# Two-layer diffusion trunk: constant products around the router's logits, the first tile ranked early, the first gating inside the planning of passes

### Which function is being tuned?

```python
# DEPTH 2, D_MODEL 1024, SEQ 256, CTX_LEN 256, N_EXPERTS 8, TOP_K 2, D_FF_EXPERT 3584
# an even layer, then the odd layer: latent attention and differential attention, out-projection,
# RMSNorm, gate, residual; then RMSNorm, shift and scale, and the experts:
def swiglu(h, w_gate, w_up, w_down):
    return (jax.nn.silu(h @ w_gate) * (h @ w_up)) @ w_down

def moe_swiglu(h, w_router, w_gate, w_up, w_down):
    logits = (h @ w_router).astype(jnp.float32)
    top_val, top_idx = lax.top_k(logits, TOP_K)
    top_w = jax.nn.softmax(top_val, axis=-1)
    gates = jnp.sum(jax.nn.one_hot(top_idx, N_EXPERTS, dtype=jnp.float32) * top_w[..., None], axis=-2)
    gates = gates.astype(h.dtype)
    out = jnp.zeros_like(h)
    for e in range(N_EXPERTS):
        out = out + gates[:, e:e + 1] * swiglu(h, w_gate[e], w_up[e], w_down[e])
    return out
```

### What does the change do?

Seven constant products instead of four stand ahead of the first tile's logits, four instead of two behind them, one ahead of the second tile's logits and three behind those, before the end of the phase. The first tile's logits get a signal of their own, and VectorE copies and ranks them right after it has normed the second tile, before it scales that tile's second half out of PSUM; the second tile is ranked after the end of the phase as before. The first gating multiply moves from behind the whole planning to behind the loop over `tries`; it waits there for the up products and the SiLU that it reads. The definitions of `add_pass`, `gate_block` and `sum_block` move up unchanged.

```diff
             def wait_oout():
+                keep_busy(6, 7)
+                route_logits(0).then_inc(S("logits"), 1)
                 keep_busy(6, 4)
-                route_logits(0)
-                keep_busy(6, 2)
 
             out_proj("oout", o_out, LATS, "on2", [xn_l[:, n, :] for n in range(2)], wait_oout)
+            keep_busy(6, 1)
             route_logits(1).then_inc(S("logits"), 1)
+            keep_busy(6, 3)
             phase_over(pe, "omix")
...
-            scale_columns(32, cols2[:, 48:56], "on2_scale")
-            mixed("o1", "on2", LATS, 2, lambda n: 2 * n + 2, 24, lambda t: fT[:, :, (t - 2) * P:(t - 1) * P],
-                  [xn_l[:, n, :] for n in range(2)], False)
-            phase_over(v, "omix")
-
-            v.wait_ge(*nth("logits", 1))
-            link(v.tensor_copy(logit[:], ps[:, 4, 0:16].rearrange("p (t e) -> p t e", t=2)))
-            for t in range(2):
+            def ranks(t):
+
+                v.wait_ge(*nth("logits", t + 1))
                 l = logit[:, t, :]
                 p0, p1 = (pair[:, n, :].rearrange("p (e j) -> p e j", e=8) for n in range(2))
-
+                link(v.tensor_copy(l, ps[:, 4, 8 * t:8 * t + 8]))
                 link(v.tensor_tensor(p0, bcm(l, 8), bch(l, 8), ALU.is_gt))
...
+
+            scale_columns(32, cols2[:, 48:56], "on2_scale")
+            mixed("o1", "on2", LATS, 2, lambda n: 2 * n + 2, 24, lambda t: fT[:, :, (t - 2) * P:(t - 1) * P],
+                  [xn_l[:, n, :] for n in range(2)], False, between=lambda n: ranks(0) if n == 1 else None)
+            phase_over(v, "omix")
+            ranks(1)
+
             signal(v.tensor_scalar(sel[:], rank[:], 1.5, None, ALU.is_lt), "selected")
...
+            def gated(s):
+                v.wait_ge(*nth("moe_read", s.end("u")))
+                for g in s.blocks:
+                    v.wait_ge(*nth("m_silu", s.count(g.b)))
+                    if s.i:
+                        v.wait_ge(*nth("m_tr", STEPS[s.i - 1].count(g.b)))
+                    gate_block(g, s.c, s.u_bank(g.b))
+
+            gated(STEPS[0])
             nth_try = C("iota")[:, 0:TRIES]
             link(v.tensor_tensor(tried_before, bch(nth_try, TRIES), bcm(nth_try, TRIES), ALU.is_gt))
...
-                if s:
-                    v.wait_ge(*nth("moe_read", s.end("u")))
-                    for g in s.blocks:
-                        v.wait_ge(*nth("m_silu", s.count(g.b)))
-                        if prev:
-                            v.wait_ge(*nth("m_tr", prev.count(g.b)))
-                        gate_block(g, s.c, s.u_bank(g.b))
+                if i and s:
+                    gated(s)
```

More of the change, by code:

```diff
@@ L2434, in _, with add_pass, gate_block, sum_block @@
                 link(v.tensor_copy(gate_tried[:, :, to], gate_in[:, :, at]))
+            def add_pass(t, done, banks=slice(6, 8)):
+                v.wait_ge(*nth("m_sc", done))
+                m2 = moe[:, t, :].rearrange("p (a b) -> p a b", a=2)
+                v.tensor_tensor(m2, m2, ps[:, banks, :], ALU.add).then_inc(S("m_acc"), 1)
+            def gate_block(g, c, bank):
+                n = g.cols(c)
+                v.tensor_tensor(hrow[:, g.b, 0:n], msil[:, g.b, 0:n], ps[:, bank, 0:n], ALU.mult).then_inc(S("m_h"), 1)
+            def sum_block(g, c, bank, to):
+                for o in range(g.strips):
+                    y = to[g.rows, g.group, g.ys * o:g.ys * o + g.ys]
+                    more = ps[g.size * o:g.size * o + g.size, bank, 0:g.ys]
+                    ins = v.tensor_copy(y, more) if c == 0 else v.tensor_tensor(y, y, more, ALU.add)
+                ins.then_inc(S("m_y"), 1)
+            def gated(s):
[6 more added lines that the diff above has]
+            gated(STEPS[0])
             nth_try = C("iota")[:, 0:TRIES]
@@ L2459, in keys_of @@
                 return lambda t, i: loop_key[:, t, bass.ds(at, 1)], lambda t: loop_gate[:, t, bass.ds(at, 1)]
[L2461 to L2476, removed]
             for s in STEPS + [None]:
```

### Where does the old version spend its time?

The page is one execution under the profiler, slowest core; times in us unless marked ns, Lnnn a source line. Parts: engine busy times, 40 slices in busy tenths (PEclk is TensorE's granted clock), DMA queues, the critical chain, the costliest instruction groups (busy, mean ns, idle before and its releaser), DMA issues.

```text
span 2438.2 us, 40429 instructions
## 1 busy us (share of the span) xinstructions
PE 2192.5 (90%) x17837; PEld 1306.2 (54%) x17837; DVE 831.9 (34%) x1676; ACT 425.7 (17%) x808; POOL 0.2 (0%) x4
## 2 busy tenths in 40 slices
PE   3999688885899999898967788999999999999896
PEld 2445577773546888765846443433333345655633
DVE  1320675767553222317235534111110111222212
ACT  2220221214432221313214310000000000000000
POOL 0000000000000000000000000000000000000000
PEclk8999799997899999999988787999999999999998
DMA  9252131322001333130330136989999999988875
GB/s 342 106 207 89 45 131 37 111 101 69 1 1 36 103 104 104 61 121 20 104 141 34 52 121 269 408 344 370 405 355 407 354 398 410 403 323 292 330 306 201
DMA packets 160515, 476.39 MB, mean 195 GB/s; under 512 B 8292, under 2 KB 34389, under 8 KB 147925
## 3 DMA queue, kind: packets, MB, share of 16 engines
q1 hardware_dynamic: 160341, 473.80, 51.7%
HBM read 472.73 MB, written 1.05 MB: 194 GB/s over the span
## 4 chain that ended last, share of the span: by engine, by line
PE 61%; DVE 7%; issue 1%; ACT 1%; DMA 1%; DVEq 0%; ACTq 0%
PE ps L1284 22%; PE ps L1294 11%; PE ps L1076 10%; PE ps L781 4%; PE ps L1093 3%; PE ps L718 3%; PE ps L1258 2%; PE ps L1250 2%; PE ps L1098 1%; PE ps L1046 1%; PE ps L1181 1%; PE ps L995 1%; PE ps L1021 1%; PE ps L770 1%; DVE mem L2475 0%
## 5 line engine op out<-in xcount | busy, mean ns | idle before, releaser
L1284 PE MATMUL ps<-mem 128*32 128x256 f32 (+3 forms) x4352 | 411.2, 412 | 11.4 <-DVE mem L2469 6.2
L1284 PEld LDWEIGHTS ps<-mem 128*32 128x32 f32 (+1 forms) x4352 | 183.2, 118 | 214.3 <-issue 150.4
L1294 PE MATMUL ps<-mem 128*32 128x256 f32 (+1 forms) x2240 | 271.1, 465 | 0.8 <-issue 0.8
L1462 ACT ACTIVATE mem<-ps 128x512 f32<-128x512 f32 (+7 forms) x276 | 148.6, 539 | 686.3 <-PE ps L718 291.5
L718 PE MATMUL ps<-const,mem 128*128 128x128 f32 (+3 forms) x853 | 150.8, 319 | 115.8 <-DVEq L2197 24.6
L1076 PE MATMUL ps<-r,r 128*128 128x512 f32 x1056 | 239.7, 389 | 1.5 <-DVEq L339 1.5
L718 PEld LDWEIGHTS ps<-const,mem 128*128 128x128 f32 (+3 forms) x853 | 114.5, 163 | 206.2 <-issue 140.9
L1076 PEld LDWEIGHTS ps<-r,r 128*128 128x128 f32 x1056 | 198.1, 188 | 43.5 <-DVEq L339 2.3
L2469 DVE TENSOR_TENSOR mem<-mem,ps 128x256 f32<-128x256 f32 (+2 forms) x56 | 27.2, 518 | 478.1 <-PE ps L1284 478.0
L1294 PEld LDWEIGHTS ps<-mem 128*32 128x32 f32 (+1 forms) x2240 | 107.9, 121 | 152.4 <-issue 124.2
L1284 PE MATMUL ps<-mem,const 128*64 128x512 f32 (+1 forms) x768 | 146.8, 540 | 0.0
(11 more groups left out here) (288 smaller groups left out, 2105.0 us busy)
## 6 DMA issues: line engine op xcount, KB each, us to landing
mem<-in_o_exp_gate SPq DMA_DIRECT2D x112, 1024.0 KB, 11.5
mem<-in_o_exp_up SPq DMA_DIRECT2D x112, 1024.0 KB, 13.9
mem<-in_o_exp_down SPq DMA_DIRECT2D x112, 1024.0 KB, 13.3
mem<-in_e_mod_w SPq DMA_DIRECT2D x12, 2048.0 KB, 13.0
mem<-in_o_mod_w SPq DMA_DIRECT2D x12, 2048.0 KB, 9.2
mem<-in_e_ffn_gate SPq DMA_DIRECT2D x11, 1024.0 KB, 5.4
mem<-in_e_ffn_up SPq DMA_DIRECT2D x11, 1024.0 KB, 7.9
mem<-in_e_w_in SPq DMA_DIRECT2D x5, 2048.0 KB, 17.8
```

Source lines behind the costliest of these rows:

```text
L1284: ins = pe.matmul(ps[g.size * s:g.size * s + g.size, bank, 0:cols], xs[:, k, g.slots], w[:, kk, cols * s:cols * s + cols], start=(k == 0), ...
L1294: ins = pe.matmul(ps[g.size * o:g.size * o + g.size, bank, 0:g.ys], turned[:, g.b, j, g.size * s:g.size * s + g.size], w[:, f, g.ys * o:g. ...
L1462: return act.activation(dst, src, ACT.Copy)
```

### What were the times without the change?

| | before |
|---|---|
| median of 3 runs | 2440.3 us (2440.09 to 2445.69) |
| the profiled execution's own time, its span | 2440.06 us, 2438.2 us |
| mean granted TensorE clock | 0.944 |
| TensorE matmul busy | 2192.5 us (90%) |
| TensorE weight load busy | 1306.2 us (54%) |
| VectorE busy | 831.9 us (34%) |
| ScalarE busy | 425.7 us (17%) |
| read from memory | 472.73 MB, 194 GB/s over the span |

### Faster or slower?

About level: a run takes 0.28% less time than it did.

The kernel after takes 2432.65 us (median of 9 runs, 2430.41 to 2439.22) against 2439.3 us (9 runs, 2434.89 to 2445.69) for the kernel before: a ratio of 0.9972 with a 95% interval of 0.996 to 0.9984, some 6.7 us, 0.28%.

A forecast was written before the change was run, and what follows sets the result against it. TensorE was taken to bound this part. The first gating's 4.8 and 1.7 us, together 6.5, with the front's minus 0.7, gave 5.8 to 6.5 us gained: 2434.0 us, range 2430.5 to 2437.5.

The forecast's parts named there:

- the front: Constants around the logits and ranking, ahead of the expert products: gain about 1 us or loss about 2.5, averaged minus 0.7.
- the gap costs clock: TensorE's 5.66 us wait for the first gating halves the clock, slowing the next 32 matmuls: another 1.7 us.
- the rest of the planning may slip: VectorE's planning left behind the moved gating multiply slips about 3.4 us into time with nothing urgent.
- the fear that weights would come late: In the expert passes, late weights could eat the gating's gain; no clipping expected, as weights land well before they are read.
- The branch that was feared: Clock still falls around the logits, four constants at 1.8 us each: front loses about 2.5 us; chance about half.
- the good branch: Products ahead of the first logits keep the clock up: front gains about 1 us; chance about half.
- the kept clock: Around the logits, clock stays up: router products, turns and constants together end about 1.5 us earlier.
- the early ranking: First tile's eight small operations done while TensorE turns the second tile: saves 2.0 us after the logits.
- The three constants behind the last logits: Between last logits and the phase end VectorE waits for, 0.9 us each at full clock: 2.7 us lost.
- The strongest way to no gain: Clock falls in front, stays low over the gather, late weights eat the gating's gain: 2440 us; slower 0.03.

The follow-up runs named there:

- the front alone: Kernel before plus only the changed constant products around the logits and the early ranking of the first tile, first gating still behind the planning: 2439.2 us, ratio 0.9998.

### Why was the prediction right, and which of its terms were off?

The forecast was 2434.0 us, range 2430.5 to 2437.5, with a little more than an even chance of a change below 0.3%; measured were 2432.65 us, 0.28% less than before. It counted 6.3 us of gain from the 2440.3 us known then (3 runs); the nine runs of the kernel before have 2439.3 us, a gain of 6.7 us. Two errors put the forecast too late, the front's term by 1.3 us (and with the wrong sign) and the time that it started from by 1.0 us. That it still came within 1.4 us is in part luck, as nine runs of the kernel after spread from 2430.41 to 2439.22 us.

**The main cause is the first gating, taken out from behind the planning.** Before, TensorE stood 5.66 us while VectorE finished the plan, and the fallen clock then stretched the next 32 matmuls to 8.80 us. After, the idle time is 0.94 us and they take 7.09 us: 4.72 plus 1.71, so 6.43 us. (With the front's 0.56 us that is 6.99; the whole stretch is 6.73 us shorter, as the first step's 64 products took 16.78 us instead of 16.50.) With the gating alone moved and nothing else changed the kernel took 2431.41 us, a ratio of 0.9971 (0.9959 to 0.9982), as good as the whole change at 0.9972. The forecast had 4.8 and 1.7 us for these two.

**That the gap costs clock was right.** In the kernel before, the granted clock fell from 1.00 to 0.50 some 2.3 us into the gap. With five products put into the gap and nothing else changed, the clock stayed at 1.00 and TensorE went on no earlier, but the 32 matmuls took 7.09 us with the DMA engines at 98%. The whole time did not show these 1.7 us (ratio 1.0001, 0.9987 to 1.0015); the trace does. So late weights do not explain the 8.80 us. The Trainium skill says of TensorE's clock, in TensorE: Matmul & The Clock Gate, section What's actually happening: "the default state is throttled, and activity releases the throttle". In this gap the traces agree, with a granted clock of 0.50 (1.2 GHz) behind the idle gap and 1.00 (2.4 GHz) where products filled it; in the gather, 7.07 of 7.10 us busy at a clock of 0.50, being busy did not raise it.

**That the rest of the planning may slip was right.** It was to slip by 3.4 us and slipped by 3.66: the plan is complete 24.95 us behind the first expert product instead of 21.29 (1495.55 less 1470.60; 1497.49 less 1476.20). Nothing waits for it: from the second group of the second step to the first products of the wide pass it is 55.36 us after (1496.00 to 1551.36) and 55.35 us before (1507.77 to 1563.12). Nor does any idle time of TensorE behind it, in either trace, end with a transfer. That also answers the fear that weights would come late. One reading in it was wrong, though nothing hung on it: the DMA queue was said to be full from the first gate products on, but the DMA engines' share was 0.13 in their first 5 us (1476.2 to 1481.4 us before) and 0.98 only behind that.

**The front was counted at minus 0.7 us and came out at plus 0.6 us.** This is the step that missed: it gave even odds to a clock that falls around the first logits, and so averaged a gain of about 1 us with a loss of about 2.5 (its own terms add up to 0.8 and minus 2.7). It did not fall: seven constants ahead cut the idle time there from 3.33 to 0.76 us and the clock stayed at 1.00 in every profiled kernel with seven, while in all four with four ahead the router products behind that idle time took 2.53 to 2.64 us instead of 1.92 us. The branch that was feared is real, only not this kernel's: with four constants ahead instead of seven, and four behind, the clock fell, and from TensorE's first turn behind the out-projection, a place that all kernels share, to the products that make the positions it was 26.05 us instead of 22.70, 2.8 us worse than before the change (23.26); the forecast had 2.5.

**The terms of the good branch**, in which the clock holds, were near. From that first turn to the end of the second logits it is 17.68 us instead of 19.12, so the kept clock brings 1.44 us (1.5 forecast). From VectorE's first read of the logits behind the phase to the end of the selection it is 2.12 us instead of 3.88, so the early ranking brings 1.76 us (2.0 forecast; the second tile keeps a copy of its own). The three constants behind the last logits cost 2.63 us (2.7 forecast): with them left out and all else as after, the position products started that much earlier, and they ran at a clock of 0.50 either way. The front's three parts nearly cancel, and with the front alone the kernel took 2439.2 us, a ratio of 0.9998 (0.9984 to 1.0011).

**The strongest way to no gain**, a fallen clock in front, a slow gather and late weights, did not come: the gather did run at a clock of 0.50, but it had done so before as well.

### What carries over to other kernels?

When one engine has a long string of small operations to do and another waits for a single result that it could give in the middle, put that operation where its inputs come ready, not where the string ends; here one 0.69 us multiply moved ahead of the last 25 small operations of the plan was nearly the whole gain. Count an idle gap of TensorE twice, once for itself and once for the products behind it that run at the low clock: here 4.72 and 1.71 us. Constant products pay where a gap is followed at once by work that needs the clock, and cost their full time where another engine waits for TensorE to end a phase: three of them cost 2.63 us here, and the three more ahead of the first logits, with four others behind, brought 3.35 us.

### What did the runs show of the hardware that was not expected?

- The clock stayed low over a long busy stretch. The gather's 32 matmuls over 64 columns took 7.09 us back to back in every kernel here, with a granted clock of 0.50 throughout, and TensorE was busy for 7.07 of 7.10 us in them in the kernel after. There the clock rose between 1476 and 1477 us, more than 5 us into the expert products.
- Identical code moves by more than this change. The first turn behind the out-projection, ahead of which all seven programs are the same, started between 1434.43 us (four constants ahead) and 1443.24 us (the front alone). Late in the kernel, the 16 expert matmuls behind the first scatter of the loop, untouched by any edit, took 4.93 us before, 6.42 us after and 5.66 us with five products in the gap; the mean granted clock around them was 0.74 before and 0.56 after. So two profiled spans say little about a change of 7 us, while a short stretch counted from a common start repeats to 0.1 us: from the first turn to the position products it is 22.70 us in both kernels whose front is that of the kernel after, and 23.26, 23.34 and 23.37 us in the three with the old one. The Trainium skill says in TensorE: Matmul & The Clock Gate, section What's actually happening, that how many matmuls run at the low clock is "run-variable". The 4.93, 6.42 and 5.66 us would fit that, but they are one execution each of three programs; no kernel was profiled twice here, so they do not show it.
